# Softmax sums in fours, modulation in pairs, one engine for the context taps, and norms moved: a two-layer hybrid diffusion block

### What is the reference?

```python
for l in range(DEPTH):
    mod_lat = (silu(c) @ w_ada[l] + b_ada[l])          # six sections of 1024; the same for c_ctx
    h = rms_norm(x, norm1_g[l]) * (1.0 + sc1) + sh1
    q1, q2, k1, k2, v, uf, uc = split(h @ w_in[l])     # rope on the latents' q and k
    p = softmax(q1 @ k1.T * s) - lam * softmax(q2 @ k2.T * s)   # 4 heads, keys: context and latents
    o = rms_norm(p @ v, subln_g) * (1.0 - lam_init)
    yf = einsum(fft(uf).real, w_f)
    z = depthwise_conv(a * sigmoid(gate), conv_w, 31) + conv_b  # latents and context apart
    yc = silu(group_norm(z)) @ w_pw2
    x = x + g1 * (concat([o, yf, yc]) @ w_out[l])
    h = rms_norm(x, norm2_g[l]) * (1.0 + sc2) + sh2
    x = x + g2 * ((silu(h @ w1) * (h @ w3)) @ w2)
    # the context tokens likewise, except in the last layer
return rms_norm(x, final_g)
```

### What was edited?

The softmax sums, until now taken two steps at a time, are issued when four steps are open (or two, where a step has no product with the values). Two pieces of the modulation accumulate in one PSUM bank, the second in rows beside the first, so that one copy, one turning product and one addition serve both. The convolution's input lies in one row for latents and context with gaps of zeros between, and the second VectorE tap of layer 0 covers 1024 latents, the gap and the context; GpSimd's taps are gone. Three Fourier folds stand ahead of the first mean. The feed-forward's late norm is spread over the second tile's up products. The final norm's sums and roots are moved earlier, its scaling is split into ScalarE (gain), GpSimd (root) and VectorE (both), and the last tile is stored in four parts. The diff, cut to its core (the rest renumbers signals and moves buffers):

```diff
-SLOT, S_COST, PV_COST, SUM_COST, TURN_COST = 10, 2, 2, 1, 2
 NE = 10
 SCALE_AT, NORM_AT, ROOT_AT, LAST_AT = (14, 11), (18, 15), (20, 17), (22, 26)
 CTX_LATER = 6
 TAPS_AT = ((4, 6, 7, 9, 10, 12, 13), (4, 5, 6, 8, 9, 14, 15, 16))
 TAPS_FIRST = (0, 1, 2, 3, 5, 8, 11)
-PTAP_EVERY = 4
+GAP = 15
...
-MOD_AT = ((6, 11), (6,))
+MOD_TILES = (0, 2, 4, 5, 7, 8, 11, 13, 14, 16)
+MOD_AT = (6, 9)
 P2_AT = ((), (), (), (), (), (0, 1), (2, 3), (4, 5, 6, 7))
 NWP = INW // 256
 NEXT_AT = ((0, 1, 2), (3, 4, 5), (6, 7))
+LATE_AT = ((0, 1), (2, 3, 4), (5, 6, 7), ())
+END_DVE = (0, 0, 4, 5)
...
-            fits = (SLOT - cost - TURN_COST) // SUM_COST
             held = open_sums[0][1] == 0 and tn and ki < 6 and open_sums[0][0] == tn
-            n = min(fits, len(open_sums), 4)
-            if n >= 2 and not held:
-                sums(n)
+            idle = out[-1][0] == "S"
+            if (len(open_sums) >= 4 or (idle and len(open_sums) >= 2)) and not held:
+                sums(min(4, len(open_sums)))
         age()
-        if l == 0 and ki - 3 in MOD_AT[tn % 2] and turns:
-            emit(("MODT", turns.pop(0)))
-        if l == 0 and ki in MOD_AT[tn % 2] and len(att_tiles(l)[tn][2]) > NCB and mods < 2 * NPIECE - MODS0:
+        if l == 0 and tn in MOD_TILES and ki == MOD_AT[1] + 3:
+            emit(("MODT", (MODS0 + mods) // 2 - 1))
+        if l == 0 and tn in MOD_TILES and ki in MOD_AT:
             emit(("MOD", MODS0 + mods))
-            turns.append(MODS0 + mods)
             mods += 1
         if (ki in TAPS_AT[l] or (l == 0 and tn == 0 and ki in TAPS_FIRST)) and taps < len(taps_dve(l)):
             out.append(("TAP", taps))
             taps += 1
...
-        if k % PTAP_EVERY == 1 and ptaps < len(taps_pool(l)):
-            out.append(("PTAP", ptaps))
-            ptaps += 1
...
-def conv_segs():
-    return [(0, 1024), (1024, 1024)]
+def conv_segs(l):
+
+    return [(0, 1024), (1024, 1024 + (GAP + NC if l < DEPTH - 1 else 0))]
 
 
 def taps_dve(l):
 
-    return [(c, j, t0, W) for c in range(2) for j in range(CONV_K) for t0, W in conv_segs()]
-
-
-def taps_pool(l):
-
-    return [(c, j, N, NC) for j in range(CONV_K) for c in range(2)] if l < DEPTH - 1 else []
+    return [(c, j, t0, W) for c in range(2) for j in range(CONV_K) for t0, W in conv_segs(l)]
...
+    early = (0, 2, 4)
+    out.extend(("AB", b) for b in early)
     for i in range(len(items) + 2):
         if i < len(items):
             out.append(("MEAN", i))
-        if i < nab:
+        if i < nab and i not in early:
...
-            u = ps.open(("mod", i), bank)
+            first = i % 2 == 0
+            if first:
+                ps.open(("mod", i // 2), bank)
+            u = ps[("mod", i // 2)]
             w.wait_ge(a_silu_c.sem, a_silu_c.after(0))
             if i < MODS0:
                 w.wait_ge(ld_wa0[i].sem, ld_wa0[i].after(0))
             w.wait_ge(u.emptied, u.before)
             for k in range(KD):
                 for g in range(4):
-                    ins = e.matmul(u.ap[32 * g:32 * g + 32, 0:128], lhsT=sc_bf[:, k, :], rhs=wa_buf(i)[:, k, g * 128:(g + 1) * 128], start=(k == 0), stop=(k == KD - 1), tile_position=(0, 32 * g))
-            ins.then_inc(u.filled, 1)
-
-        def mod_turn(i, bank):
-
-            m = ps[("mod", i)]
-            u = ps.open(("modt", i), bank, emptiers=2)
+                    ins = e.matmul(u.ap[32 * g:32 * g + 32, 0:128], lhsT=sc_bf[:, k, 2:34] if first else sc_bf[:, k, 0:32], rhs=wa_buf(i)[:, k, g * 128:(g + 1) * 128], start=(first and k == 0), stop=(not first and k == KD - 1), tile_position=(0, 32 * g))
+            if not first:
+                ins.then_inc(u.filled, 1)
+
+        def mod_turn(b, bank):
+
+            m = ps[("mod", b)]
+            u = ps.open(("modt", b), bank, emptiers=2)
             w.wait_ge(m.emptied, m.after)
             w.wait_ge(u.emptied, u.before)
-            e.matmul(u.ap[:, 0:8], lhsT=mstage[i % 2][:], rhs=pick_f, start=True, stop=True).then_inc(u.filled, 1)
+            e.matmul(u.ap[:, 0:16], lhsT=mstage[b % 2][:], rhs=pick_f, start=True, stop=True).then_inc(u.filled, 1)
...
-        for i in range(MODS0):
-            mod_piece(i, bank1())
-            if i == 2:
+        for b in range(MODS0 // 2):
+            bank = bank1()
+            mod_piece(2 * b, bank)
+            if b:
                 norm_sum(0, 0, 0, sq1, bank1())
-            if i:
-                mod_turn(i - 1, bank1())
-        mod_turn(MODS0 - 1, bank1())
+            mod_piece(2 * b + 1, bank)
+            mod_turn(b, bank1())
...
+            def last_sum(i):
+                u = ps.open(("fnorm", i), up_t[0] % 4)
+                up_t[0] += 1
+                if i < len(LAT) - 1:
+                    w.wait_ge(a_square.sem, a_square.after(n_norm(DEPTH, 0, 0) + i))
+                w.wait_ge(u.emptied, u.before)
+                for k in range(KD):
+                    if i == len(LAT) - 1:
+                        w.wait_ge(a_square_end.sem, a_square_end.after(k))
+                    ins = e.matmul(u.ap, lhsT=ones_bf, rhs=sqF[i % 2][:, k, :], start=(k == 0), stop=(k == KD - 1))
+                ins.then_inc(u.filled, 1)
+
             def ffn_down(gi, i):
                 g0, gn = GROUPS[gi]
                 W = TILES[FT[l][i]][1]
                 act = ps[("up_g", l, gi, i, gn - 1)]
                 w.wait_ge(act.emptied, act.after)
                 for m in range(KD):
+                    if last and m == 5 and gi == len(GROUPS) - 1 and i == len(LAT) - 1:
+                        last_sum(i - 1)
...
+                if last and up and up[0] == len(GROUPS) - 1 and up[1] >= 2:
+                    last_sum(up[1] - 2)
                 if down:
                     ffn_down(*down)
-                    if last and down[0] == len(GROUPS) - 1 and down[1]:
-                        last_sum(down[1] - 1)
...
-                if i >= 2:
-                    w.wait_ge(d_y.sem, d_y.after((i - 1) * KD - 1))
-                e.activation(out=rstdF[i % 2], in_=logF, func=AF.Exp, scale=-0.5).then_inc(*a_rstd.one())
+                if i >= 3:
+                    w.wait_ge(p_y.sem, p_y.after(n_pool(i - 3, KD - 1)))
+                e.activation(out=rstdF[i % 3], in_=logF, func=AF.Exp, scale=-0.5).then_inc(*a_rstd.one())
+
+            def last_gain(i):
+
+                for k in range(END_DVE[i], KD):
+                    e.activation(out=XR[i][:, k, :], in_=XR[i][:, k, :], func=AF.Copy, scale=vT[:, DEPTH * VROWS + k:DEPTH * VROWS + k + 1]).then_inc(*a_gain.one())
...
+                    if i == len(LAT) - 1 and m == 6:
+                        last_root(i - 1)
                     o = ps[("down", l, len(GROUPS) - 1, i, m)]
                     w.wait_ge(o.emptied, o.after)
                     ins = e.activation(out=sqF[i % 2][:, m, :], in_=XR[i][:, m, :], func=AF.Square)
-                ins.then_inc(*a_square.one())
+                    if i == len(LAT) - 1:
+                        ins.then_inc(*a_square_end.one())
+                if i < len(LAT) - 1:
+                    ins.then_inc(*a_square.one())
...
+                        if (gi, i) == (0, 1):
+                            for k in LATE_AT[jj]:
+                                p2_shift(len(FT[l]) - 1, k)
                 if up == (0, 0):
                     norm_root(l, 1, FT[l][-1], log2, rstd2)
-                    for k in range(KD):
-                        p2_shift(len(FT[l]) - 1, k)
+                if last and up and up[0] == len(GROUPS) - 1 and up[1] >= 2:
+                    last_root(up[1] - 2)
+                    last_gain(up[1] - 2)
                 if last and down and down[0] == len(GROUPS) - 1:
                     last_squares(down[1])
-                    if down[1]:
-                        last_root(down[1] - 1)
+                    if down[1] == len(LAT) - 2:
+                        last_gain(down[1])
             if last:
                 last_root(len(LAT) - 1)
+                last_gain(len(LAT) - 1)
...
-        def mod_copy(i):
-            u = ps[("mod", i)]
-            if i >= 2:
-                t = ps[("modt", i - 2)]
+        def mod_copy(b):
+            u = ps[("mod", b)]
+            if b >= 2:
+                t = ps[("modt", b - 2)]
                 w.wait_ge(t.filled, t.full)
-            copy_out(u, mstage[i % 2][:], u.ap[:, 0:128])
-
-        def mod_add(i):
-            l, pc = divmod(i, NPIECE)
-            u = ps[("modt", i)]
+            copy_out(u, mstage[b % 2][:], u.ap[:, 0:128])
+
+        def mod_add(b):
+            l, pc = divmod(2 * b, NPIECE)
+            u = ps[("modt", b)]
             w.wait_ge(u.filled, u.full)
             for v in range(2):
-                e.tensor_tensor(out=modT[:, l, 4 * pc:4 * pc + 4, v], in0=u.ap[:, 0:8].rearrange("p (r v) -> p r v", v=2)[:, :, v], in1=vT[:, l * VROWS + R_BADA + 4 * pc:l * VROWS + R_BADA + 4 * pc + 4], op=ALU.add).then_inc(u.emptied, 1)
```

(116 more changed lines are left out.)

42 lines of the change are left out of this document (15 added, 27 removed).

### Where does the old version spend its time?

The page is one execution under the profiler, slowest core; times in us unless marked ns, Lnnn a source line. Parts: engine busy times, 40 slices in busy tenths (PEclk is TensorE's granted clock), DMA queues, the critical chain, the costliest instruction groups (busy, mean ns, idle before and its releaser), DMA issues.

```text
span 2277.8 us, 41778 instructions; the slowest of 8 cores (2269.4 to 2277.8 us)
## 1 busy us (share of the span) xinstructions
PE 2101.1 (92%) x15154; PEld 972.4 (43%) x15154; DVE 1299.2 (57%) x1706; ACT 1081.5 (47%) x1405; POOL 328.9 (14%) x315
## 2 busy tenths in 40 slices
PE   1899888889799999999998999999989899999996
PEld 1345334333344545455444444333334344444442
DVE  1454788887555434444445555888855444434447
ACT  2454888889565111111113658999965511111124
POOL 2232465560200000000001230000010000000000
PEclk8999999999899999999999999999999999999998
DMA  9810856442552130330357202111155213302203
GB/s 176 155 40 17 136 99 105 87 75 55 166 145 33 24 56 1 56 43 1 42 93 177 76 1 52 52 45 44 44 154 153 31 26 56 52 5 42 42 1 148
DMA packets 92613, 159.71 MB, mean 70 GB/s; under 512 B 4544, under 2 KB 73728, under 8 KB 87936
## 3 DMA queue, kind: packets, MB, share of 16 engines
q0 software_dynamic: 77456, 73.93, 23.1%
q1 hardware_dynamic: 14960, 83.10, 11.3%
HBM read 214.00 MB, written 16.95 MB: 101 GB/s over the span
## 4 chain that ended last, share of the span: by engine, by line
PE 69%; ACT 15%; issue 7%; DVE 6%; DMA 2%; POOL 1%; ACTq 0%; DVEq 0%; another core or an unknown queue 0%; POOLq 0%
PE ps L950 27%; PE ps L966 14%; ACT arena L1130 11%; PE ps L643 5%; PE ps L927 5%; PE ps L712 3%; PE ps L674 3%; PE ps L692 3%; PE ps L655 2%; DMA arena<-w_ada 2%; PE ps L666 1%; PE ps L606 1%; PE ps L744 1%; DVE arena L1452 1%; ACT arena L1026 1%
## 5 line engine op out<-in xcount | busy, mean ns | idle before, releaser
L950 PE MATMUL ps<-arena 128*128 128x512 bf16 (+1 forms) x3168 | 659.6, 369 | 10.7 <-ACT arena L1249 10.7
L1130 ACT ACTIVATE arena<-ps 128x1024 bf16<-128x1024 f32 x580 | 555.0, 1023 | 43.5 <-PE ps L692 38.0
L1249 ACT ACTIVATE arena<-ps 128x512 f32<-128x512 f32 (+1 forms) x198 | 113.0, 573 | 787.9 <-PE ps L950 787.8
L950 PEld LDWEIGHTS ps<-arena 128*128 128x128 bf16 x3168 | 310.7, 98 | 350.8 <-issue 18.4
L1548 DVE TENSOR_TENSOR arena<-ps,arena 128x512 bf16<-128x512 f32 (+1 forms) x198 | 130.7, 662 | 499.6 <-PE ps L950 478.2
L712 PE MATMUL ps<-arena 64*128 64x512 bf16 x2296 | 341.8, 382 | 6.0 <-DVE arena L1458 5.8
L966 PE MATMUL ps<-arena 128*128 128x512 bf16 (+1 forms) x1584 | 337.0, 370 | 8.3 <-DVE arena L1568 8.3
L1568 DVE SCALAR_TENSOR_TENSOR arena<-ps,s_modT,arena 128x512 f32<-128x512 f32 (+1 forms) x432 | 298.2, 718 | 39.4 <-PE ps L966 15.1
L1452 DVE SCALAR_TENSOR_TENSOR arena<-arena,s_vT 128x1024 f32<-128x1024 bf16 x240 | 307.5, 1329 | 0.0
L692 PE MATMUL ps<-arena 64*128 64x256 bf16 x2320 | 228.2, 275 | 42.8 <-ACT arena L1130 38.4
L966 PEld LDWEIGHTS ps<-arena 128*128 128x128 bf16 x1584 | 155.0, 98 | 181.2 <-issue 15.8
(11 more groups left out here) (124 smaller groups left out, 1663.0 us busy)
## 6 DMA issues: line engine op xcount, KB each, us to landing
arena<-w_ada POOLq DMA_DIRECT2D x24, 1024.0 KB, 11.2
arena<-w_ffn POOLq DMA_DIRECT2D x24, 1024.0 KB, 18.9
arena<-rcp SPq DMA_DIRECT2D x34, 512.0 KB, 4.1
arena<-xT SPq DMA_DIRECT2D x8, 2048.0 KB, 14.6
arena<-xs SPq DMA_DIRECT2D x7, 2048.0 KB, 12.4
arena<-w_in POOLq DMA_DIRECT2D x18, 512.0 KB, 37.5
arena<-w_ffn POOLq DMA_DIRECT2D x12, 768.0 KB, 15.4
arena<-dft SPq DMA_DIRECT2D x6, 1453.5 KB, 14.5
```

The lines of the kernel that those rows point to most:

```text
L950: ins = e.matmul(u.ap[:, 0:W], lhsT=wb[:, k, jj * 128:(jj + 1) * 128], rhs=h2T[:, k, t0:t0 + W], start=(k == 0), stop=(k == KD - 1))
L1130: e.activation(out=Ebufs[n_s % NE], in_=ps.pair(u.bank), func=AF.Exp, scale=0.125).then_inc(u.emptied, 1)
```

### How fast was the old version?

| | |
|---|---|
| time, median of 3 runs | 2279.48 us (2278.22 to 2587.35) |
| the profiled execution's own time | 2279.38 us |
| its span, slowest core | 2277.8 us (cores 2269.4 to 2277.8) |
| TensorE busy | 2101.1 us, 92% |
| VectorE busy | 1299.2 us, 57% |
| ScalarE busy | 1081.5 us, 47% |
| GpSimd busy | 328.9 us, 14% |
| the chain that ended last, by engine | PE 69%, ACT 15%, issue 7%, DVE 6%, DMA 2% |

### Did it help?

Change in run time: -0.9%.

The changed kernel takes 2258.73 us (median, 2255.66 to 2261.14) against 2278.85 us for the kernel before: a ratio of 0.991, 95% interval 0.989 to 0.9929. That is 20 us gained where 35 were forecast. Some executions are several per cent longer (2587.35 us among the four of the kernel before); medians are of all executions, ratios leave such ones out. The profiled execution took 2257.92 us, with a span of 2256.4 us on its slowest core (2247.1 to 2256.4).

A forecast was written before the change was run, and what follows sets the result against it. ScalarE was taken to limit the second layer's attention; in the first no engine is full, TensorE and ScalarE wait in turns. Gains 12 + 4 + 9 + 10 = 35 us gave 2244 us, range 2226 to 2264.

The forecast's parts named there:

- the likeliest case: Whole kernel: 2244 us, with a chance of 0.74 for a time within 2%.
- First attention: First layer's attention: sums in fours save 13 us of TensorE, fewer turning products a few more; 12 of about 16 gained.
- GpSimd's interference: First layer's attention: VectorE's wider taps add about 21 us, GpSimd's work and interference go; taken as even.
- The first mean: Before the first mean: TensorE waits 8.8 us for the last taps; three folds put there hide about 4 us.
- Start of the feed-forwards: Start of both feed-forwards: spreading the late norm's eight shifts, with the clock the 10.7 us wait costs, gives 9 us.
- The end: Kernel's end: 24 scalings take 15.98 us; only the last tile's remain, split, about 4 to 5 us: 10 us gained.
- The rival that was named: First layer's attention: wider taps add 21 us, GpSimd's absence gives nothing back; about 2282 us, no chance of its own.

### Why the prediction's range held while most of its terms missed

The forecast was 2244 us, 35 us under the kernel before, in a range of 2226 to 2264; the time was 2258.73, 20 us under. The direction and the range held, the likeliest case did not. The gain has two main causes of about equal size. One is that GpSimd's convolution taps are gone: with nothing but those left out, the kernel before took 2269.4 us, and its first attention 330.0 us instead of 341.6 (329.0 in the changed kernel). The other is the feed-forward's late norm, spread out: the starts of the two feed-forwards became 2.4 to 4.1 and 6.7 us shorter; that is read from the traces before and after, and no run isolates it. What kept the gain at 20 us is the final norm, whose gain on ScalarE and whose split cost time instead of saving it.

- **First attention, forecast 12 us from cheaper softmax sums on TensorE; measured 12.6, but not from them.** The step that failed is the price: four steps summed together were taken to cost 0.18 us less than twice two, about 16 us of TensorE time with the fewer turning products, of which 12 were counted as gained. That price is the difference of two lengths in the timeline (0.62 us and twice 0.40), and what the timeline lists for TensorE overlaps: from a group's start to the start of the next product it is 0.56 us against twice 0.33, 0.1 us less, and the kernel before already summed four steps at once 12 times in that stage. With the new rule for the sums alone the time stayed where it was (ratio 0.9999, 0.9988 to 1.001), and TensorE's busy time in the stage fell by 1.8 us. With the old rule put back into the changed kernel the stage took 330.6 us. That the forecast and the measured number of this stage agree is chance, and without it the sum would have been off by some 10 us more.
- **GpSimd's interference, taken as even with VectorE's wider taps.** This is where the gain was. On VectorE's busy time in the first attention the two are not far apart: it fell from 277.7 to 255.5 us with GpSimd's taps left out, and the wider taps put 16 back (251.1 with the second tap narrowed to 1024 columns, 266.7 in the changed kernel). But what counts is where VectorE is waited for. Without the interference VectorE's operations at a tile's end got faster, the squares of the attention's norm from 930 to 692 ns, and TensorE's wait for these squares in that stage from 7.4 us to none, which is most of the 11.6 us; where the rest lies is open. Most of the 271 further columns lie where VectorE has room: with them the wait is 3.5 us, without them 1.2, and the stage became only 2 to 3 us shorter when they were taken away.
- **The first mean, forecast 4 us from three Fourier folds put ahead of it; nothing gained.** The wait for the last taps fell only from 8.8 to 7.5 us, and the stretch before the first mean grew from 12.0 to 12.7, to 11.8 with the narrow tap: the folds fill a small part of the wait, and the end of the taps sets the length. The stretch behind it, from which the folds were taken, did not get shorter (52.0 and 51.7 us).
- **Start of the feed-forwards, forecast 9 us; about 9 to 11 measured.** This term was right in mechanism and size. The first two tiles' up products and the first tile's down products, up to the third tile, took 41.7 us in the first feed-forward before and 37.6 to 39.3 after, by core. In the second they took 45.2 us on the profiled core before (1780.66 to 1825.89) and 38.5 after (1763.17 to 1801.69), the granted clock there going from 0.92 to 1.00. The first feed-forward gained some 3 us more, which the forecast did not have, in its last group, where a wait of TensorE for VectorE fell from 5.05 to 2.78 us; the cause of that is open.
- **The end, forecast 10 us; it cost about 3.** The second feed-forward should have kept its 6.7 us and is only 1.2 faster, so 5.5 were lost in its last group; 2.4 came back behind it. Two steps failed. ScalarE's gain was counted as free, but it stands ahead of the squares in ScalarE's order: TensorE waited 3.74 us for them and then ran at a granted clock of 0.50, the lower of its two levels; with the gain left out for the first two tiles the feed-forward took 465.2 us instead of 473.8. And only the last tile's scalings were to remain behind the last product, split over VectorE and GpSimd in 4 to 5 us. The last two tiles' 16 remained, and the two engines slowed each other: VectorE's nine took 13.10 us, 1.75 each beside GpSimd and 0.74 alone. On VectorE alone all 16 took 10.69 us, and the stretch behind the last product 16.6 us instead of 19.8.

The rival that was named, VectorE as the new limit of the first attention, did not come: in the middle of that stage it is busy 81.13 us of 100, as before (80.80), and ScalarE has come nearer to its own limit (90.45 us after 85.42).

### What carries over to other kernels?

An engine with idle time is no free help for another: ask first whether their operations slow each other, by comparing the time of one and the same operation beside the helper and without it (here 1.75 and 0.74 us). The saving on a group of operations is not the difference of two lengths in a timeline where the groups overlap; take the time from a group's start to the start of what follows. Where two engines take turns, follow the chain at the turn of a tile: most of the 11.6 us lay in TensorE's waits for one short operation of VectorE there. And before moving work onto a third engine, look at what stands behind it in that engine's order: here two runs of 5.00 us on an engine with room cost TensorE 8.6 us.

### What did the runs show of the hardware?

VectorE and GpSimd hold each other up, and where VectorE's inputs lie makes a difference. In the first attention VectorE's operations with two inputs in SBUF took 6% to 34% longer beside GpSimd's taps (789 ns for 747, 930 for 692), while those with their one input in PSUM took the same within a nanosecond (1748 and 1748, 1223 and 1224). The Trainium skill, "SBUF — State Buffer", section "Who interferes with whom", states that a VectorE instruction with two SBUF inputs contends with a GpSimd instruction that reads SBUF, and one with at most one SBUF input, outside the two-port modes, does not; these rows agree on both sides.

When both scaled at once, an operation of VectorE took 1.74 to 1.75 us for the seven beside GpSimd's, against 0.75 and 0.74 for the one before and the one after them, and one of GpSimd 1.68 (11.79 over seven) against 1.23 (9.87 over eight) when VectorE was not scaling: the two run nearly one after the other. The Trainium skill, "SBUF — State Buffer", section "SBUF: two separate sides", tells of an exclusive lock held for a whole instruction rather than a shared bandwidth; that 16 operations came out slower on two engines than on one fits it.

After a wait of 3.74 us in the last group TensorE was granted the lower clock, as this stretch of the kernel after shows (PEclk is the third number from the end):

```profile
2230.40:2234.00 3.60, 3.56 (x9) 1.31 (x10) 0.00 (x0) 3.60 (x7) 1.38 (x2) 0.50 0.42 173
```

This wait cost more than itself: the eight products behind it took 3.57 us, where the same eight for the tile before took 1.89.
